# A third PSUM bank for the input projections during retention, in a two-layer hybrid decoder step on eight cores

## The edit

A function `pb(g, b)` gives the banks of a projection: [0, 1, 7] for the five units 0 to 4 (the four blocks of retention and the mLSTM's first block, whose projections run in the period of retention's last block), and [0, 1] for the other three. All nine `p_` steps of TensorE's program rotate over it; the other engines find the bank by the key of the result. Bank 7 is now held by turns by projections and by the samples' parts `rs`, with the same rule of waiting for the last holder. `memkv` stays on [0, 1], whose position the retention projections no longer move.

```diff
     PB, XB, NB, DB = [0, 1], [2, 3, 4], [5, 6], 7
+
+    def pb(g, b):
+        return [0, 1, 7] if 4 * g + b <= NBLK else [0, 1]
+
...
         def p_qk(l, g, b, qk):
-            R.rotate(PB)
+            R.rotate(pb(g, b))
...
         def p_rv(l, g, b, c):
-            R.rotate(PB)
+            R.rotate(pb(g, b))
...
         def p_gate(l, g, b, i):
-            R.rotate(PB)
+            R.rotate(pb(g, b))
...
```

## What the kernel has to compute

```python
def _mixer_layer(x, ...):
    hn = _rms_norm(x, norm_w)
    proj = jnp.einsum('btd,de->bte', hn, w_in)
    (r_q, r_k, r_v, r_g, m_q, m_k, m_v, m_o, m_g, m_i, m_f,
     s_u, s_g, a_q, a_g) = jnp.split(proj, SPLIT_IDX, axis=-1)
    rq = _rope(heads(r_q, RET_HEADS), pos)
    rk = _rope(heads(r_k, RET_HEADS), pos) * (RET_DH ** -0.5)
    ro, ret_new = _retention(rq, rk, heads(r_v, RET_HEADS), ret_s)
    ret_out = _head_norm(ro, ret_gn) * jax.nn.silu(r_g)
    ...                       # mLSTM -> ml_out, S5 -> s5_out, cross-attention -> xa_out
    mix = jnp.concatenate([ret_out, ml_out, s5_out, xa_out], axis=-1)
    return x + jnp.einsum('bte,ed->btd', mix, w_out), ...

def _retention(q, k, v, s0):          # chunks of 128 tokens
    def step(s, inp):
        qi, ki, vi = inp
        inner = jnp.einsum('bhld,bhmd->bhlm', qi, ki) * decay
        o = (jnp.einsum('bhlm,bhme->bhle', inner, vi)
             + jnp.einsum('bhld,bhde->bhle', qi * q_decay, s))
        s = s * chunk_decay + jnp.einsum('bhld,bhle->bhde', ki * k_decay, vi)
        return s, o
```

## Baseline

| | |
|---|---|
| time, median of 3 runs | 1163.69 us (1161.29 to 1170.92) |
| the profiled execution | 1167.59 us; span of the slowest core 1166.1 us |
| spans of the 8 cores | 1157.4 to 1166.1 us |
| PE (TensorE matmuls) busy | 897.6 us, 77% |
| DVE (VectorE) busy | 659.6 us, 57% |
| ACT (ScalarE) busy | 475.0 us, 41% |
| mean granted TensorE clock, slowest core | 0.894 |
| projections, L685, 128x512 | x1536, 413 ns each, idle before them 30.0 us in all |
| projections, L691, 128x256 and 128x260 | x512, 281 ns each, idle before them 21.0 us in all |

### One profiled run, no edit

One profiled execution on the slowest core, in us unless ns is written; L12 is line 12 of the kernel. 1 busy time (PEld: TensorE's weight loads), 2 busy tenths in 40 slices (PEclk: granted clock), 3 DMA queues, 4 the chain that ended last, 5 costly groups with the idle time before them and its releaser, 6 DMA issues.

```text
span 1166.1 us, 19435 instructions; the slowest of 8 cores (1157.4 to 1166.1 us)
## 1 busy us (share of the span) xinstructions
PE 897.6 (77%) x6964; PEld 442.5 (38%) x6964; DVE 659.6 (57%) x1329; ACT 475.0 (41%) x718; POOL 117.0 (10%) x164
## 2 busy tenths in 40 slices
PE   0266886777886789968999796788887879968992
PEld 0023442444443454323444353344443444423440
DVE  0255477866797731533573556976797732533564
ACT  0352133452544645654134124344543655554131
POOL 2000000006230001101000000005330001100000
PEclk9988896997999959989999998798998859989996
DMA  9943253300001245936967434320001245933264
GB/s 180 244 121 87 74 88 98 51 4 8 1 2 19 40 125 53 217 115 159 241 220 160 139 68 118 37 39 8 1 1 19 37 127 52 206 128 124 73 217 146
DMA packets 85693, 112.19 MB, mean 96 GB/s; under 512 B 10016, under 2 KB 55264, under 8 KB 84576
## 3 DMA queue, kind: packets, MB, share of 16 engines
q1 hardware_dynamic: 55344, 72.71, 20.9%
q0 software_dynamic: 30256, 38.24, 20.0%
HBM read 105.49 MB, written 26.91 MB: 114 GB/s over the span
## 4 chain that ended last, share of the span: by engine, by line
PE 57%; DVE 18%; issue 10%; ACT 9%; DMA 3%; SPq 2%; DVEq 1%; ACTq 0%
PE ps L685 23%; PE ps L1053 8%; PE ps L691 3%; DVE s_wch L1548 3%; PE ps L1029 3%; DVE s_F L1548 3%; PE ps L1009 3%; PE ps L710 2%; PE ps L900 2%; DMA s_bifs<-bifs 2%; SPq L2263 2%; PE ps L703 2%; ACT L1219 1%; DVE s_Cml L1556 1%; PE ps L987 1%
## 5 line engine op out<-in xcount | busy, mean ns | idle before, releaser
L685 PE MATMUL ps<-s_hnT,s_wch 128*128 128x512 bf16 x1536 | 393.9, 413 | 30.0 <-ACT s_qb L1224 14.3
L685 PEld LDWEIGHTS ps<-s_hnT,s_wch 128*128 128x128 bf16 x1536 | 153.1, 104 | 236.1 <-issue 98.6
L1219 ACT ACT_TABLE_LOAD x85 | 109.1, 1283 | 2.5 <-PEq L337 1.1
L1548 DVE TENSOR_TENSOR s_F<-ps,s_F 128x512 f32<-128x512 f32 x80 | 51.3, 686 | 103.2 <-ACT s_F L1449 63.1
L1053 PE MATMUL ps<-s_mix,s_wch 128*128 128x512 bf16 x384 | 94.9, 379 | 0.0
L691 PE MATMUL ps<-s_wch,s_hnT 128*128 128x260 bf16 (+1 forms) x512 | 65.9, 281 | 21.0 <-DVE s_F L1548 7.6
L691 PEld LDWEIGHTS ps<-s_wch,s_hnT 128*128 128x128 bf16 x512 | 49.0, 100 | 31.9 <-issue 22.5
L1224 ACT ACTIVATE s_F<-ps 128x512 f32<-128x512 f32 (+1 forms) x80 | 43.8, 603 | 30.7 <-PE ps L990 25.2
L1053 PEld LDWEIGHTS ps<-s_mix,s_wch 128*128 128x128 bf16 x384 | 37.4, 98 | 45.0 <-issue 1.1
L1548 DVE TENSOR_TENSOR s_ET<-ps,s_kf 128x512 bf16<-128x512 f32 x64 | 41.1, 684 | 21.9 <-PE ps L806 20.3
L2171 POOL DMA_DIRECT2D s_wch<-w_in x14 | 12.6, 901 | 387.0 <-PE ps L806 225.0
(11 more groups left out here) (310 smaller groups left out, 1442.7 us busy)
## 6 DMA issues: line engine op xcount, KB each, us to landing
s_wch<-w_in POOLq DMA_DIRECT2D x12, 1024.0 KB, 11.2
s_F<-c_rope SPq DMA_DIRECT2D x8, 1024.0 KB, 7.5
s_hnT<-xT SPq DMA_DIRECT2D x2, 2048.0 KB, 12.2
s_xb<-xT SPq DMA_DIRECT2D x2, 2048.0 KB, 20.4
s_F<-xT SPq DMA_DIRECT2D x2, 2048.0 KB, 25.9
s_mix<-xT SPq DMA_DIRECT2D x2, 2048.0 KB, 24.4
s_mix<-ck POOLq DMA_DIRECT2D x8, 512.0 KB, 7.0
s_F<-ck POOLq DMA_DIRECT2D x8, 512.0 KB, 9.0
```

Source lines behind the costliest of these rows:

```text
L685: ins = e.matmul(ps[:, :], lhsT=wb[:, kt, c0:c0 + 128], rhs=hnT[:, kt, ts(b)], start=(kt == 0), stop=(kt == 7))
L1219: e.preload_act_table_set(home)
L1548: return e.tensor_tensor(out=out, in0=a, in1=b, op=op)
```

## A guess before measuring

No engine was taken to bound retention alone: PE and DVE feed each other through the banks. A gain of 2 to 2.5 us a layer gave 1163.7 - 5 = about 1159 us, range 1148 to 1167 us.

## On the chip

About level: a run takes 0.44% less time than it did.

The changed kernel took 1162.76 us (median of 22 runs) beside 1168.34 us for the kernel before (22 runs in the same series). The ratio of the two is 0.9956, with a 95% interval of 0.9937 to 0.9974: about 5 us faster.

A forecast was written before the change was run, and what follows sets the result against it.

The forecast's parts named there:

- TensorE's waits for banks 0 and 1: Retention periods: the change can remove PE's waits for these banks, 10.4 us in layer 0.
- The ceiling: Removable waits for banks 0 and 1: 10.4 us in layer 0, about 21 us over both layers.
- the share of it that would arrive: A fifth to a quarter of the removable bank waits becomes gain, 2 to 2.5 us a layer.
- the absorption: PE comes sooner to steps waiting for data, not a bank; these waits grow by what the others lose.
- the three waits: Layer 0: value projections behind rotary products 4.0 us, projections behind copies of values 3.1, first mLSTM queries 3.3.
- The steps that would take up the gain: PE's data waits behind ScalarE, 6.8 us, and behind VectorE's masked products, 5.2 us, would grow.
- the squares' sum: PE's wait behind ScalarE, 6.8 us, said to grow as the bank waits shrink.
- the scores behind VectorE's masked products: PE's data wait of 5.2 us, said to grow as the bank waits shrink.
- VectorE's wait for ScalarE's squares: DVE's largest own wait, 12.9 us in four times; hangs on the recurrence's end, only in part on PE.
- Layer 1 to be alike: Layer 1 taken to have the same removable waits as layer 0's 10.4 us, about 21 us in all.
- The way to a slower kernel: Bank 7 waits between projections and sample parts: seven results a layer, over 1 us each, about 1174 us; slower by over 1%: 0.06.

## Afterwards

### Why the prediction was right in its outcome, and which steps missed

The prediction was 1159 us, 5 us less than the 1163.7 us known before, with within 1% as the likeliest outcome. Measured were 1162.76 us beside 1168.34 us in the same series, 0.4% or about 5 us faster. The way to it was right in part: TensorE's waits for banks 0 and 1 were the right thing to look at, and most of them did go. That the total agrees is partly luck. It was added up from 2 to 2.5 us in each of two layers; layer 0 gave more than that, layer 1 nothing, and the two errors cancelled.

**The main cause of the outcome.** The third bank frees TensorE from waits for banks 0 and 1. That made layer 0 3.9 us shorter (543.4 to 539.5 us until its first output projection, medians of the eight cores), and a like gain in layer 1 is taken back by a collision on bank 7, which the sample tokens' retention parts use as well. There, the first sample part waits 4.4 us (median of the cores; 2.5 to 4.4 us) for the last of VectorE's rotary products, and a value projection behind the sample parts waits 1.8 to 1.9 us more. Both come from the bank at which the layer starts, its phase: 52 projections per layer leave a rotation of three one bank further. With the rotation set back at each layer's start, and nothing else changed, the kernel took 0.9894 of the time of the kernel before instead of 0.9956, and the part from layer 0's first output projection to the last matmul fell from 601.3 to 594.4 us (599.9 us before the change). With the collision in both layers it took 1.0015. So the loss was shown by taking it away and by adding it.

**The ceiling, and the share of it that would arrive.** Counted were 10.4 us of removable bank waits in a layer, and a fifth to a quarter of them as gain, 2 to 2.5 us, because data waits would take up the rest. The 10.4 us leave out the first unit's period, where there were another 2.9 us (core 0). In layer 0 the three waits fell to 0.8 us, two new ones of 3.1 and 2.1 us came with the sharing of bank 7, and 3.9 us arrived, over a third of the 10.4. So the share was too small, and what held the gain down was not only the absorption. As landmarks serve the starts of the state products (the matmuls that multiply a unit's queries by the state). In layer 0 the first comes 1.1 us earlier, the second follows it 4.4 us sooner (36.3 to 31.9 us), the third follows 1.5 us later (35.8 to 37.3 us), and it is in this stretch that the two new waits stand; the fourth follows 0.7 us sooner (31.4 to 30.7 us). That these waits are the cost of the third stretch was read from the traces and not isolated by a run. With the third bank in retention's own four blocks alone, and not in the mLSTM's first, layer 0 gained nothing (543.7 us until its first output projection).

The second unit shows both the gain and its limit. TensorE's gate projection just before the second state product, on core 0, before and after (start, us, idle time before it and its releaser):

```profile
173.67 3.57 PE L685 MATMUL ps<-s_hnT,s_wch 128*128 128x512 bf16 x8 [2.86 <-ACT s_vr L1224]
```

```profile
170.48 1.89 PE L689 MATMUL ps<-s_hnT,s_wch 128*128 128x512 bf16 x8
```

On all eight cores and in both layers it waited 2.9 us for a bank before the change and its eight matmuls then took 3.5 to 3.6 us; after the change it did not wait and they took 1.89 us. So with the wait went a lower clock behind it, which the prediction had not counted. The chain before the second state product on core 0 of the kernel before, ScalarE's timeline (start, us, line, idle time before it and its releaser):

```profile
173.16 0.64 ACT L1224 ACTIVATE s_vr<-ps 128x260 bf16<-128x260 f32 x2
173.82 1.28 ACT L1219 ACT_TABLE_LOAD   x1
177.34 0.60 ACT L1224 ACTIVATE s_gt<-ps 128x512 bf16<-128x512 f32 x1 [2.23 <-PE ps L685]
177.83 0.62 ACT L1320 ACTIVATE s_Sb<-s_Sret 128x512 bf16<-128x512 f32 x1
```

and of the changed kernel:

```profile
172.55 0.65 ACT L1228 ACTIVATE s_vr<-ps 128x260 bf16<-128x260 f32 x2
173.22 1.28 ACT L1223 ACT_TABLE_LOAD   x1
174.51 0.60 ACT L1228 ACTIVATE s_gt<-ps 128x512 bf16<-128x512 f32 x1
175.29 0.63 ACT L1324 ACTIVATE s_Sb<-s_Sret 128x512 bf16<-128x512 f32 x1 [0.19 <-DVE s_Sret L1560]
```

Before, TensorE's gate projection waited for a bank until ScalarE had copied the values, ScalarE then waited 2.23 us for that projection, and its copy of the state stood behind. Now the projection has been done before, and the copy of the state is released by VectorE's recurrence (`s_Sret`) instead. The copy starts 2.54 us earlier and no more, because the limit has passed to VectorE, on all eight cores. That is the absorption which the prediction named. Counted from the first state product the copy comes 1.5 us sooner on this core and 4.3 to 6.0 us sooner on the others.

**The steps that would take up the gain.** The prediction said that two waits would grow. It called the line of the state product "the squares' sum"; that was a misreading, since that line multiplies the queries by the state and waits for ScalarE's copy of the state. This wait did grow, from 6.8 to 8.4 us in layer 0 on the slowest cores, but by far less than the 9.6 us that the bank waits lost. The other, the scores behind VectorE's masked products, did not grow: it stayed at 5.2 us. VectorE's wait for ScalarE's squares, which was to depend on TensorE only in part, fell from 11.2 to 7.4 us in the median of the cores and did not fall on core 0 (10.5 and 10.9 us).

**"Layer 1 to be alike".** This step failed. The two layers have the same program but not the same banks: the rotation carries its position across. Layer 1's opening, from layer 0's first output projection to its own first state product, grew from 128.8 to 137.2 us, where layer 0's, from the start, fell from 142.8 to 141.7 us. With the third bank in layer 0 alone, the part from layer 0's first output projection to the last matmul took 599.6 us, against 601.3 us with it in both and 599.9 us without it, so layer 1 gained nothing by it.

**The way to a slower kernel.** The prediction named the right mechanism, a sample part waiting for a projection's read-out, and mis-sized it as something over 1 us for each of seven results in a layer. In layer 0, where the phase is good, the sharing made waits of 3.1, 2.1 and 0.9 us and one of up to 0.7 us; where it was bad, the first sample part's wait and the value projection's behind it put off the next state product by 9 to 10 us. It was not weighed with its likelihood of happening in one layer and not in the other, and that is why the change gave 0.44% where the same three banks in a good phase gave 1.06% (0.65 to 1.47%).

**The clock's part.** The first wait of 4.4 us is about half of the 9.0 us by which layer 1's opening shrank when the rotation was set back. From the start of the first sample part to the first state product, layer 1 took 21.2 us in the changed kernel and 16.7 us with the rotation set back (medians of the eight cores). The same matmuls stand in both. TensorE's waits in this stretch add up to 4.5 and 2.8 us, and the difference is the value projection's wait for bank 7; the rest, in which it did not wait, is 16.7 and 13.9 us. So of the 9.0 us some 4.4 are the first wait, 1.7 more waiting behind it and 2.8 the same matmuls at a lower clock. Core 0 from 655 to 682 us, changed kernel (columns: stretch, its length, busy time of PE, PEld, DVE, ACT, POOL with counts, granted clock, DMA share, GB/s):

```profile
655.00:682.00 27.00, 20.56 (x185) 12.74 (x186) 6.84 (x22) 6.33 (x13) 0.00 (x0) 0.62 0.12 40
```

and with the rotation set back:

```profile
655.00:682.00 27.00, 24.03 (x248) 15.52 (x249) 13.79 (x38) 9.69 (x19) 1.55 (x2) 0.94 0.19 60
```

The granted clock is 0.62 against 0.94, and 185 matmuls are done against 248, on the core where the difference is largest. The records show the lower of TensorE's two levels after the wait: eight matmuls of 512 columns in 3.57 us beside 1.89 us. Over the eight cores the granted clock of this stretch is 0.62 to 0.94 in the changed kernel (median 0.76) and 0.81 to 1.00 with the rotation set back (median 0.94). The Trainium skill says in "TensorE: Matmul & The Clock Gate", section "HAM oscillation — how this bites in real kernels", that waits between bursts of matmuls bring the array back to half rate, so that a burst begins cold; this trace agrees on six of the eight cores, where the eight matmuls behind the wait took 2.6 to 3.6 us; on the other two they took 1.89 us. The part of the clock was read from durations and not isolated by a run.

**Rotating banks at all.** The Trainium skill advises in "Perfetto Trace Analysis", section "Optimizing Tensor Performance", that independent groups of matmuls rotate through different PSUM banks, so that one group's read-out overlaps the next group's matmuls. The trace agrees for the projections (idle time before the 512-column ones, slowest cores, 30.0 to 14.0 us). The collision shows the price when the added bank already has another user.

### What to carry to other kernels

When a bank or buffer joins a rotation and also keeps a fixed user, work out who holds it just before each of that user's turns, in every layer or pass: a rotation whose length does not divide the number of takes drifts, and a pass that looks like the first can have the bad phase. Put the fixed user behind a holder whose read-out comes early in the reading engine's order; here that is one line, which sets the rotation back at the start of each layer, and with it the ratio to the kernel before was 0.9894 (in a later series, over six runs) where the change alone had 0.9956. The profiled executions, where the last matmul ends at 1143.2 us before, at 1138.1 us with the change and at 1135.7 us with the line (medians of the cores), put the step lower. To find such a thing, compare landmarks stage by stage over all cores, because a gain in one layer and a loss in the next leave the busy shares unmoved and hide each other in the total.

### What the runs showed of the hardware that was not expected

In the bad phase a wait of TensorE of 2.5 to 4.4 us, with one of 1.8 to 1.9 us behind it, went with a next state product that came 9.0 to 10.4 us later, while matmuls between the two ran at the lower clock (3.57 us for eight of 512 columns beside 1.89 us) on several cores. The cores of one execution differed in it: the same eight matmuls in layer 1 took between 1.89 and 3.57 us. In the kernel before, a gate projection behind a wait of 2.9 us took 3.5 to 3.6 us on all eight cores and in both layers; with the wait gone it took 1.89 us.
